# Moving one convolution tap per tile from VectorE to GpSimd, with two more places for split weights

## The edit

GpSimd gets eight products instead of seven for all tiles but the last, and VectorE 19 taps instead of 20; the last tile keeps seven products and its 15 taps on VectorE. VectorE's chains are now of ten even and nine odd taps, and behind a tile's sum one even step is issued ahead of the first odd one. The parts of the first projection's chunks 2, 3, 6 and 7 are written to `hh` and `hl`, the operand buffers of the second projection, which are free until the layer norm; a chunk there waits only for the chunk four before it. GpSimd now adds up a tile's products first and makes the low part of chunk j+3 behind them; ScalarE makes the high part of chunk j+3 in the middle of tile j's products, and that of chunk 2 ahead of the first sigmoid. The loops of ScalarE and GpSimd over the tiles are unrolled.

```diff
-PE_TAPS, POOL_TAPS = 4, 7
+PE_TAPS, POOL_TAPS, POOL_LAST = 4, 8, 7
 DVE_TAPS = TAPS - PE_TAPS - POOL_TAPS
-HALF_CHAIN = DVE_TAPS // 4
+EVENS, ODDS = (DVE_TAPS + 1) // 2, DVE_TAPS // 2
+        lent = tuple(t.rearrange("p t n -> p (t n)") for t in (hh[:, :, :], hl[:, :, :]))
+        def weights(c):
+            if c < DT and c // 2 % 2:
+                return lent[c % 2][:, 0:CW], lent[c % 2][:, CW:2 * CW]
+            return whi[:, c % 2, :], wlo[:, c % 2, :]
+        def weights_free(eng, c, h=0):
+            if c >= DT + 2:
+                eng.wait_ge(chunk_done, h * 2 + (c - 1))
+            elif c >= 4:
+                eng.wait_ge(chunk_done, c - 3)
...
             rest(2)
-            add_products(0)
-            rest(3)
-            add_products(1)
-            with pool.Fori(1, DT // 2 - 1) as h:
-                for j in range(2):
-                    rest(2 + j, h)
-                    add_products(j, h)
+            for j in range(DT - 2):
+                add_products(j)
+                rest(3 + j)
...
-            rest(DT)
             add_products(DT - 2)
             pool.wait_ge(shift_ready, 1)
             for j in range(3):
                 shift(j)
-            add_products(DT - 1)
+            add_products(DT - 1, POOL_LAST)
...
+                    if i == 3 and j < DT - 1:
+                        head(c0 + j + 3)
...
-            sigmoid(0)
             head(c0 + 2)
-            conv_products(0)
-            sigmoid(1)
-            head(c0 + 3)
-            conv_products(1)
-            with act.Fori(1, DT // 2 - 1) as h:
-                for j in range(2):
-                    tap_weights(j, h)
-                    sigmoid(j, h)
-                    head(c0 + j + 2, h)
-                    conv_products(j, h)
+            for j in range(DT):
+                if j >= 2:
+                    tap_weights(j)
+                if j == DT - 1:
...
+                sigmoid(j)
+                conv_products(j, POOL_LAST if j == DT - 1 else POOL_TAPS)
...
             def middle(j, h, n, first, last):
                 for m in range(first, last):
-                    tap_add(j, h, 1, m, n + (2 * m - 1))
-                    tap_add(j, h, 0, HALF_CHAIN + m, n + 2 * m)
+                    tap_add(j, h, 0, EVENS // 2 + m, n + max(2 * m - 1, 0))
+                    if m < ODDS - EVENS // 2:
+                        tap_add(j, h, 1, m, n + 2 * m)
```

More of the change, by code:

```diff
@@ L505, in rest, with add_products @@
                 p, w = c % 2, WIDTH[c]
+                hi, lo = weights(c)
                 pool.wait_ge(hi_ready, h * 2 + (c + 1))
[L507 to L514, removed]
+                weights_free(pool, c, h)
+                pool.tensor_tensor(lo[:, 0:w], wraw[:, p, 0:w], hi[:, 0:w], ALU.subtract).then_inc(lo_ready, 1)
+            def add_products(j, n=POOL_TAPS):
+                for i in range(1, n):
+                    pool.wait_ge(products_scaled, j * POOL_TAPS + i + 1)
                     if i > 1:
-                        pool.wait_ge(products_added, h * (2 * POOL_TAPS - 2) + (j * (POOL_TAPS - 1) + i - 1))
+                        pool.wait_ge(products_added, j * (POOL_TAPS - 1) + i - 1)
                     pool.tensor_tensor(pool_sum[j % 2], product[0] if i == 1 else pool_sum[j % 2], product[i],
@@ L539, in _ @@
                 shift(j)
-            add_products(DT - 1)
-            pool.wait_ge(products_added, DT * (POOL_TAPS - 1))
+            add_products(DT - 1, POOL_LAST)
+            pool.wait_ge(products_added, (DT - 1) * (POOL_TAPS - 1) + POOL_LAST - 1)
             pool.tensor_tensor(pool_sum[1], pool_sum[1], RS[:, :], ALU.subtract).then_inc(products_shifted, 1)
@@ L595, in head @@
                 act.wait_ge(raw_loaded[p], h * 16 + 16 * (c // 2 + 1))
-                if c >= 2:
-                    act.wait_ge(chunk_done, h * 2 + (c - 1))
-                act.activation(whi[:, p, 0:w], wraw[:, p, 0:w], ACT.Copy).then_inc(hi_ready, 1)
+                weights_free(act, c, h)
+                act.activation(weights(c)[0][:, 0:w], wraw[:, p, 0:w], ACT.Copy).then_inc(hi_ready, 1)
             def square(stage, src, j=0):
@@ L729, in _, with tap_weights @@
             c0 = START["pw1"]
-            def tap_weights(j, h=0):
-                if not isinstance(h, int) or j + 2 * h >= 2:
-                    act.wait_ge(pe_taps_done, h * 2 + (j - 1))
+            def tap_weights(j):
+                if j >= 2:
+                    act.wait_ge(pe_taps_done, j - 1)
                 for k in range(PE_TAPS):
-                    ins = act.activation(diag[j % 2][k], ident, ACT.Copy, scale=tap(k, j, h))
+                    ins = act.activation(diag[j % 2][k], ident, ACT.Copy, scale=tap(k, j))
@@ L737, in tap_weights, with sigmoid @@
                 ins.then_inc(diag_ready, 1)
[L739 to L742, removed]
+            def sigmoid(j):
+                multiplied(act, c0 + j)
                 act.activation(SQ[:, j % 2, :], ps[:, 2 * (j % 2) + 1, :], ACT.Sigmoid,
-                               bias=bias_).then_inc(gate_ready, 1)
@@ L746, in conv_products @@
-            def conv_products(j, h=0):
-                gated(act, j, h)
-                for i in range(POOL_TAPS):
+                               bias=vec("b_pw1", DT + j)).then_inc(gate_ready, 1)
+            def conv_products(j, n=POOL_TAPS):
+                gated(act, j)
+                for i in range(n):
                     if i >= 4:
[L750 to L756, removed]
+                        act.wait_ge(products_added, j * (POOL_TAPS - 1) + max(1, i - 4))
+                    elif i == 0 and j:
+                        act.wait_ge(products_added, j * (POOL_TAPS - 1))
+                    act.activation(product[i], shifted(PE_TAPS + i, j), ACT.Copy,
+                                   scale=tap(PE_TAPS + i, j)).then_inc(products_scaled, 1)
+                    if i == 3 and j < DT - 1:
+                        head(c0 + j + 3)
@@ L760, in _ @@
             for i in range(LAST_TAPS):
-                act.activation(last_diag[i], ident, ACT.Copy, scale=tap(PE_TAPS + POOL_TAPS + i, 1, DT // 2 - 1))
-            sigmoid(0)
+                act.activation(last_diag[i], ident, ACT.Copy, scale=tap(PE_TAPS + POOL_LAST + i, DT - 1))
             head(c0 + 2)
-            conv_products(0)
-            sigmoid(1)
-            head(c0 + 3)
-            conv_products(1)
-            with act.Fori(1, DT // 2 - 1) as h:
-                for j in range(2):
-                    tap_weights(j, h)
-                    sigmoid(j, h)
-                    head(c0 + j + 2, h)
-                    conv_products(j, h)
-            for j in range(2):
-                tap_weights(j, DT // 2 - 1)
-                if j:
+            for j in range(DT):
+                if j >= 2:
+                    tap_weights(j)
+                if j == DT - 1:
                     act.wait_ge(shift_summed, 1)
@@ L779, in _ @@
                     act.activation(RS[:, :], ps[:, SHIFT, :], ACT.Copy).then_inc(shift_ready, 1)
-                sigmoid(j, DT // 2 - 1)
-                head(c0 + j + DT)
-                conv_products(j, DT // 2 - 1)
+                sigmoid(j)
+                conv_products(j, POOL_LAST if j == DT - 1 else POOL_TAPS)
             root_table()
@@ L1425, in end_and_begin @@
             def end_and_begin(j, h, n):
-                for m in range(HALF_CHAIN):
-                    tap_add(j - 1, h, 1, HALF_CHAIN + m, n + (2 * m - 1))
+                for m in range(EVENS // 2):
+                    tap_add(j - 1, h, 1, ODDS - EVENS // 2 + m, n + (2 * m - 1))
                     tap_add(j, h, 0, m, n + 2 * m)
-                tile_sum(j - 1, h, n + (2 * HALF_CHAIN - 1))
+                tile_sum(j - 1, h, n + EVENS - 1)
             def middle(j, h, n, first, last):
                 for m in range(first, last):
-                    tap_add(j, h, 1, m, n + (2 * m - 1))
-                    tap_add(j, h, 0, HALF_CHAIN + m, n + 2 * m)
+                    tap_add(j, h, 0, EVENS // 2 + m, n + max(2 * m - 1, 0))
+                    if m < ODDS - EVENS // 2:
+                        tap_add(j, h, 1, m, n + 2 * m)
             gate(0)
-            evens = 2 * HALF_CHAIN - 1
-            for m in range(evens):
+            for m in range(EVENS - 1):
                 tap_add(0, 0, 0, m, m)
             gate(1)
[L1441 to L1444, removed]
+            begun = EVENS + ODDS - EVENS // 2
+            for m in range(ODDS - EVENS // 2):
+                tap_add(0, 0, 1, m, EVENS - 1 + m)
+            tap_add(0, 0, 0, EVENS - 1, EVENS - 1)
             with dve.Fori(0, DT // 2 - 1) as h:
@@ L1448, in _ @@
                     end_and_begin(j, h, n)
-                    middle(j, h, n + 2 * HALF_CHAIN, 0, 1)
+                    middle(j, h, n + EVENS, 0, 1)
                     gate(j + 1, h)
-                    middle(j, h, n + 2 * HALF_CHAIN, 1, HALF_CHAIN)
-            j, h, left = 1, DT // 2 - 1, DVE_TAPS - LAST_TAPS
```

(20 more changed lines are left out.)

## The computation

```python
def conformer_conv(h, w_pw1, b_pw1, w_dw, b_dw, ln_g, ln_b, w_pw2, b_pw2):
    u = h @ w_pw1 + b_pw1
    a, gate = jnp.split(u, 2, axis=-1)
    u = a * jax.nn.sigmoid(gate)
    u = jnp.pad(u, ((0, 0), (CONV_WIDTH - 1, 0), (0, 0)))
    u = lax.conv_general_dilated(u, w_dw[:, None, :], window_strides=(1,), padding='VALID',
                                 dimension_numbers=('NWC', 'WIO', 'NWC'),
                                 feature_group_count=D_MODEL) + b_dw
    u = jax.nn.silu(layer_norm(u, ln_g, ln_b))
    return u @ w_pw2 + b_pw2
```

## Where the time went without the edit

| what | value |
|---|---|
| median of three runs | 1967.37 us (1965.99 to 1967.47) |
| the profiled execution's own time, and its span | 1967.99 us, 1966.1 us |
| busy: TensorE, VectorE, ScalarE, GpSimd | 98%, 42%, 39%, 34% |
| end of the first projection's last chunk on TensorE | 136.12 us |
| first gate on VectorE ends; TensorE's first taps start | 33.50 us; 34.21 us |
| sigmoid, gate (mean of one) | 0.69 us, 0.75 us |
| VectorE ends the last tile's convolution sum | 160.34 us |
| TensorE ends the sums of the layer norm | 162.46 us |
| stretch 63 to 93 us: TensorE, VectorE, GpSimd busy | 29.09, 29.38, 24.57 of 30.00 us |

### Its profile

How to read it: one execution, slowest core, us unless ns; L and a number is a source line. 1 busy time by engine, 2 the same in 40 slices (tenths; PEclk the granted TensorE clock), 3 DMA queues, 4 the chain that set the end, 5 groups by cost and what they waited for, 6 DMA issues and landing times.

```text
span 1966.1 us, 24881 instructions
## 1 busy us (share of the span) xinstructions
PE 1920.9 (98%) x9826; PEld 1598.5 (81%) x9826; DVE 826.5 (42%) x1368; ACT 775.7 (39%) x1162; POOL 670.7 (34%) x208
## 2 busy tenths in 40 slices
PE   6998999999999999999999999999999999999999
PEld 5665988888897768888888897778998898888887
DVE  6996721111266363711111377755552352112122
ACT  6565432222345452523132356754454342222221
POOL 2884043434301400244443303222122403434442
PEclk9999999999999999999999999999999999999999
DMA  5111264222221301332222312111113323222222
GB/s 190 65 44 66 69 127 96 105 87 106 89 89 49 123 1 44 108 107 86 107 85 99 111 60 86 65 49 60 43 60 113 107 86 108 90 103 86 107 80 91
DMA packets 30366, 169.40 MB, mean 86 GB/s; under 512 B 3739, under 2 KB 6076, under 8 KB 13372
## 3 DMA queue, kind: packets, MB, share of 16 engines
q1 hardware_dynamic: 30268, 168.01, 25.4%
HBM read 162.22 MB, written 5.77 MB: 85 GB/s over the span
## 4 chain that ended last, share of the span: by engine, by line
PE 91%; DVE 4%; ACT 2%; issue 1%; POOL 1%; DMA 0%; SPq 0%; DVEq 0%; POOLq 0%; ACTq 0%
PE ps L2055 63%; PE ps L2076 8%; PE ps L2410 4%; PE ps L2476 3%; PE ps L2167 2%; PE ps L2568 1%; ACT whi L598 1%; PE ps L2138 1%; POOL wlo L509 1%; PE ps L2586 1%; PE ps L2317 1%; PE ps L2316 1%; DVE wlo L1248 1%; PE ps L2299 1%; PE ps L2334 1%
## 5 line engine op out<-in xcount | busy, mean ns | idle before, releaser
L509 POOL TENSOR_TENSOR wlo<-wraw,whi 128x2048 fp32r<-128x2048 f32 (+5 forms) x142 | 588.3, 4144 | 1269.0 <-ACT whi L598 1269.0
L598 ACT ACTIVATE whi<-wraw 128x2048 fp32r<-128x2048 f32 (+4 forms) x160 | 279.5, 1747 | 373.5 <-PE ps L2055 350.1
L2055 PE MATMUL ps<-xh,whi 128*128 128x512 f32 x1044 | 413.9, 396 | 4.8 <-DVE xl L1228 3.7
L2055 PE MATMUL ps<-xl,whi 128*128 128x512 f32 x1044 | 407.5, 390 | 0.0
L2055 PE MATMUL ps<-xh,wlo 128*128 128x512 f32 x1044 | 407.3, 390 | 0.0
L2055 PE MATMUL ps<-hh,whi 128*128 128x512 f32 x752 | 295.8, 393 | 5.9 <-DVE hl L1488 5.7
L2055 PE MATMUL ps<-hh,wlo 128*128 128x512 f32 x752 | 293.6, 390 | 0.0
L2055 PE MATMUL ps<-hl,whi 128*128 128x512 f32 x752 | 293.6, 390 | 0.0
L2055 PEld LDWEIGHTS ps<-xh,whi 128*128 128x128 f32 x1044 | 196.7, 188 | 50.5 <-issue 9.2
L2055 PEld LDWEIGHTS ps<-xl,whi 128*128 128x128 f32 x1044 | 196.8, 188 | 43.1 <-issue 3.1
L2055 PEld LDWEIGHTS ps<-xh,wlo 128*128 128x128 f32 x1044 | 196.7, 188 | 41.3
(11 more groups left out here) (330 smaller groups left out, 2822.8 us busy)
## 6 DMA issues: line engine op xcount, KB each, us to landing
wraw<-stream SPq DMA_DIRECT2D x132, 1024.0 KB, 4.8
wraw<-stream SPq DMA_DIRECT2D x12, 768.0 KB, 4.2
wraw<-stream SPq DMA_DIRECT2D x6, 384.0 KB, 3.3
resid<-x SPq DMA_DIRECT2D x4, 512.0 KB, 5.0
wraw<-stream SPq DMA_DIRECT2D x8, 256.0 KB, 3.1
branch_scratch<-RS SPq DMA_DIRECT2D x8, 256.0 KB, 2.0
wraw<-stream SPq DMA_DIRECT2D x4, 512.0 KB, 3.8
out<-resid SPq DMA_DIRECT2D x4, 512.0 KB, 2.8
```

What stands on the lines that cost most here:

```text
L509: pool.tensor_tensor(wlo[:, p, 0:w], wraw[:, p, 0:w], whi[:, p, 0:w], ALU.subtract).then_inc(lo_ready, 1)
L598: act.activation(whi[:, p, 0:w], wraw[:, p, 0:w], ACT.Copy).then_inc(hi_ready, 1)
L2055: ins = pe.matmul(ps[:, bank + n, :], wt[:, p, w], xt[:, k0 + k, :], start=k == 0 and q == 0, stop=k == k_tiles - 1 and q == 2)
```

## Expected

TensorE was taken to bound the kernel, first projection included, with VectorE nearly as full. Terms 2.06 + 1.2 - 1.1 = 2.2 us less gave 1965.2 us, between 1962.6 and 1967.8, no change by the 0.2% bound (0.70).

## Timing with the edit

The edit cost 0.81% of the run time.

The changed kernel took 1982.85 us (median of four runs, 1981.27 to 1984.28) against 1966.68 us for the kernel before (four runs, 1965.25 to 1967.47). The ratio is 1.0081 with a 95% interval of 1.0068 to 1.0093: 16 us slower, where 2.2 us less had been forecast.

What follows compares the result with a forecast made beforehand.

Steps and rivals of the forecast that it cites:

- 2.2 us less: Whole kernel: 2.06 us and 1.2 us of TensorE's waits saved, less 1.1 us for chunk 2's earlier high part.
- The step of the prediction that failed: GpSimd's additions in each tile, no longer behind a low part, should be ready when VectorE wants them; 3.3 us of waits go.
- GpSimd's cycle of 13.6 us, under TensorE's 14.5 us: GpSimd per tile: seven additions of 1.29 us and a low part of 4.56 us, 13.6 us against TensorE's 14.5 us.
- 3.3 us of TensorE's waits to be gained, 1.1 us lost to the early high part of chunk 2: TensorE's taps: 2.06 us and 1.2 us of late-gate waits go; ScalarE's 1.91 us high part before the first sigmoid costs 1.1.
- Nothing behind the last gate, where VectorE meets GpSimd's last sum: After the last gate: no change; VectorE has one step fewer but meets GpSimd's last sum, and TensorE's sums end close behind.
- The way to slower, GpSimd late with its additions by 0.5 us a tile, for about 1970 us: GpSimd starts 4.56 us behind, never catches up, holds gates 0.5 us more a tile; slower by more than 0.2% got 0.06.

## Looking back

### Why the prediction was wrong

The main cause: VectorE's step that takes up GpSimd's sum of products is the one convolution step with both tensor inputs in SBUF, and it does not run while a GpSimd instruction that began before it runs. The change lets GpSimd begin its subtraction of 4.6 us, which makes the low part of a later chunk of weights, in the instant that its additions are done, and that is when this step is due. The next tile's gate stands behind the step on VectorE, and TensorE's taps wait for the gate. With this step's second input taken from PSUM instead, which leaves GpSimd's sums out of seven tiles but keeps every instruction and wait, the kernel took 1966.46 us and not 1982.85 us; that is all of the loss (ratio to the kernel before 0.9999, interval 0.9989 to 1.0009).

The Trainium skill states this in "SBUF — State Buffer", sections "Who interferes with whom" and "Summary: rules for kernel authors": a VectorE instruction with two SBUF inputs contends with a GpSimd instruction that reads SBUF, and the second one to issue blocks until the first is done. The traces here agree: from the third tile's gate to the seventh's the step took 3.5 to 4.3 us and ended 0.56 us behind the low part each time, and steps with one tensor input in SBUF ran 0.75 us beside the same low part. Where the step had begun first, 0.10 us ahead of a GpSimd subtraction, the step took 0.75 us and the subtraction 1.78 us, where the shortest of its kind took 1.26 us.

The step of the prediction that failed was: since a tile's additions no longer stand behind a low part, they should be ready when VectorE wants them, and the waits go. The first half held: the additions were done before the step began. The second did not follow, because being ready is not being able to run. The trace of before had the sign, two of these steps of 1.61 and 1.64 us beside GpSimd's subtractions where the other six took 0.75 to 0.76 us with GpSimd idle, and the prediction didn't read it.

How about 3 us a step become 16 us in all is a ring. A late gate makes the tile's products late, and from the third tile on GpSimd then idles 2.66 us for them in each tile, with its additions (9.85 us) and the low part (4.6 us) behind that idle time and the next step behind the low part: 2.66 + 9.85 + 4.6 = 17.1 us for a tile. The gates of the third to the eighth tile show it (last minus first start, divided by five; the changed kernel was timed beside the kernel before at 1966.68 us, the others at 1966.34):

| kernel | gate of the third tile | gate of the eighth tile | us a tile | median us |
|---|---|---|---|---|
| before | 63.12 | 138.03 | 14.98 | 1966.34 |
| changed | 68.83 | 153.77 | 16.99 | 1982.85 |
| changed, seven products | 65.17 | 143.04 | 15.57 | 1972.62 |
| changed, low parts in four pieces | 65.64 | 141.94 | 15.26 | 1970.69 |
| changed, the step's input from PSUM | 64.14 | 136.72 | 14.52 | 1966.46 |

Five tiles at 2.0 us more each are 10.0 us; the other 5.7 us are there at the third tile's gate (68.83 against 63.12 us). Of these, 3.6 us were there at the second tile's gate (50.33 against 46.75 us), which no held step precedes: the high part of chunk 2 came first, and the first taps took 5.37 us. Such a start need not cost anything by itself. With the step's input from PSUM the first gate was as late (34.95 against 35.09 us), though its first taps took only 3.67 us, and the third came at 64.14 us.

Point by point:

- *GpSimd's cycle of 13.6 us, under TensorE's 14.5 us*: mis-sized. It took an addition at its mean of 1.29 us, but additions that depend on one another take 1.42 us each with the gaps between them (seven in 9.92 us). With the low part that is 9.92 + 4.58 = 14.5 us, no slack at all. In the kernel with the input from PSUM GpSimd had nearly no gap from 34.49 us to the last tile.
- *3.3 us of TensorE's waits to be gained, 1.1 us lost to the early high part of chunk 2*: the second term measured about twice its size. With the step's input from PSUM, TensorE's waits ahead of the third to seventh taps fell from 2.06 us to 0.42 and the one ahead of the last taps from 2.77 us to 1.83, together 2.6 us; but ahead of the first taps, where it had not waited before, it idled 2.19 us (1.93 us in the changed kernel). Neither shows in the time: that kernel takes 0.1 us more than the one before, within an interval of 0.1%, or about 2 us, either way. With the high part moved back as well it took 1966.47 us, because the third tile's gate hangs on GpSimd, which begins at nearly the same time in both (34.24 and 34.49 us): what TensorE gained at the first taps it waited at the third, 2.65 us. The sum of 2.2 us less counted waits of TensorE as if each could go by itself.
- *Nothing behind the last gate, where VectorE meets GpSimd's last sum*: held. From the start of the last taps to the second projection it took 29.30 us before (138.87 to 168.17) and 29.26 us after (154.62 to 183.88).
- *The way to slower, GpSimd late with its additions by 0.5 us a tile, for about 1970 us*: the right place and sign, another mechanism. GpSimd's additions take the same time in the kernel whose step reads PSUM, and the loss is gone there.

TensorE's clock looks like a second cost, and for the most part it is not an added one here. The granted clock of the changed kernel in four of its sets of taps (windows: stretch, us, busy time and instructions of each engine, granted clock, DMA share, GB/s):

```profile
69.67:75.04 5.37, 5.37 (x9) 2.35 (x10) 5.17 (x8) 5.37 (x7) 3.73 (x3) 0.68 0.47 183
86.74:90.41 3.67, 3.67 (x9) 1.75 (x10) 3.67 (x6) 3.67 (x5) 2.18 (x2) 1.00 0.73 268
104.15:109.52 5.37, 5.37 (x9) 2.35 (x10) 5.17 (x8) 5.37 (x7) 3.73 (x3) 0.68 0.51 185
138.34:143.70 5.36, 5.36 (x9) 2.34 (x10) 5.17 (x8) 5.36 (x7) 3.73 (x3) 0.68 0.00 0
```

Behind the idle times of 3.05, 2.84 and 2.50 us the mean of 0.68 lies between the full level of 2.4 GHz and the lower one of 1.2 GHz, and the taps take 1.7 us longer; behind 0.80 us it is the full level. But from the third tile on the set that follows a slow one waited 0.80 us, and the set that follows a normal one 2.5 to 3 us: the next gate is late anyway, and slow taps only fill the time until it comes. Only the last slow set, in the last tile's projection, has no such wait behind it. There VectorE idled 1.88 us ahead of the last gate for ScalarE's sigmoid, which follows the projection, so that up to 1.7 us of the 16 may be the clock's. No run tried this, and the idle time that came before that slow set was itself the late gate's.

### What to carry to other kernels

Before you hand work from VectorE to GpSimd, list the VectorE instructions that read two operands from SBUF and look which GpSimd instruction would run beside each; the step that picks up GpSimd's result is the likely one, and work queued right behind that result can hold it up by nearly its whole length (here 4.33 us beside a low part of 4.57 us). A second input from PSUM took the stall away here, in a run that left the sums out and so is a test and not a cure; shorter GpSimd instructions cut the stall to one piece. When you sum up waits, follow the ring of engines round once with the real distance between instructions: an engine that becomes full sets the pace, and a wait that you remove at one place can come back at the next.

### What the runs showed of the hardware that was not expected

- A VectorE instruction that is held up by GpSimd counts as busy in the profile, not as idle: the group's mean rose to 3117 ns with 0.5 us of idle time in all. The list of waits does not name GpSimd for it (the 0.5 us put down to GpSimd are the last tile's); the two timelines side by side show it.
- It is the running instruction that holds it, not the queue: with four pieces of the low part (5.44 us) the step took 1.63 us, with one of 4.6 us up to 4.33 us.
- The hold goes both ways. GpSimd's subtractions of 1.26 us took 1.72 and 1.78 us where they began while such a step ran, and a piece of a low part 1.73 us where the one before it took 1.30 us. With the step's input from PSUM, the same three subtractions beside the step took 3.73 us together, against 4.25 us in the changed kernel.
- How long TensorE was idle did not alone decide on its clock in these traces. Ahead of the first taps it idled 1.93 us in the changed kernel and the taps took 5.37 us; with the step's input from PSUM it idled 2.19 us there and they took 3.67 us, at a granted clock of 1.00 (against 0.68). What else decides is open; nothing was run on it.
